# A causal convolution of 31 taps: rows copied to four shifts of 32 channels, products of 128x32 in place of 128x128 diagonals

### Which function is being tuned?

```
def conformer_conv_mixer(xn, pw1_w, pw1_b, dw_w, dw_b, ln_w, ln_b, pw2_w, pw2_b):
    h = xn @ pw1_w + pw1_b                      # 256 x 2048
    a, gate = split(h, 2, axis=-1)
    h = a * sigmoid(gate)                       # 256 x 1024
    # depthwise and causal: y[t, c] = sum over w in 0..30 of h[t - 30 + w, c] * dw_w[w, c]
    h = conv_general_dilated(h, dw_w[:, None, :], (1,), [(30, 0)],
                             feature_group_count=1024) + dw_b
    h = silu(layer_norm(h, ln_w, ln_b))
    return h @ pw2_w + pw2_b
...
x = x + conformer_conv_mixer(rms_norm_2(x, norm_mix[1]), ...)
```

### What was edited?

Tiles 3 to 7 go to TensorE whole, and tiles 0 to 2 stay on VectorE. For each of the five tiles, 16 transfers issued by SyncE copy 32 channels of HP at a shift s of 0 to 3 columns to partitions 32s of HQ, for each quarter j of the channels. A product then contracts 4 shifts x 32 channels into 32 output channels; eight products, 4 columns apart, cover 31 taps (the 32nd weight is zero), and four quarters j write to four partition ranges of one bank. The weights WQ are arranged in the router stage by 16 small products with parts of the identity and two ScalarE copies; VectorE expands them into DG during the feed-forward stage ahead of the convolution. The ScalarE diagonals are gone, eight filler products in the router stage too. Buffers are placed anew.

```diff
-SPLIT_AT = 24
-TAPS = [(f, w) for f in (5, 6, 7) for w in range(31)] + [(4, w) for w in range(SPLIT_AT, 31)]
-NDG = 16
+ON_DVE, ON_PE = (0, 1, 2), (3, 4, 5, 6, 7)
+QW = 284
...
         convc, sbc, finl = (Landed(sem(n)) for n in ("conv_landed", "sb_landed", "final_landed"))
+        quad_in = {f: Landed(sem(f"quads{f}_landed")) for f in ON_PE}
         s_out = sem("out_landed")
...
         RWB = sb("RWB", [128, 144])
+        WQ = sb("WQ", [128, 256])
...
-        HP = eight(ar(4096, 2288))
-        CA = eight(ar(6384, 2048))
-        CG = two(ar(8432, 512))
-        CQ = eight(ar(8944, 2048))
-        BO = ar(10992, 1024)
-        LR, LRR = ar(12016, 256), ar(12272, 256)
-        DG = ar(0, 128 * NDG).rearrange("p (w n) -> p w n", w=NDG)
+        HP = eight(ar(10352, 2304))
+        CA = eight(ar(12656, 2048))
+        CG = two(G2B[:, 512:1024])
+        CQ = eight(ar(4096, 2048))
+        BO = G1B
+        LR, LRR = G2B[:, 0:256], G2B[:, 256:512]
+        DG = {f: ar(4096 + 1024 * n, 1024) for n, f in enumerate(ON_PE)}
+        HQ = {f: ar(o, 4 * QW).rearrange("p (j n) -> p j n", j=4) for f, o in zip(ON_PE, (0, 1136, 2272, 9216, 0))}
...
                 sp.wait_ge(*xr.at("x", stage, 3))
+            def quads(f):
+                sp.wait_ge(*vec.at("hp", f // 2))
+                if f == 7:
+                    sp.wait_ge(*mm.at("tile_taps", 3))
+                for s in range(4):
+                    for j in range(4):
+                        sp.dma_start(HQ[f][32 * s:32 * s + 32, j, :],
+                                     HP[32 * j:32 * j + 32, f, s:s + QW]).then_inc(*quad_in[f]())
...
                     sp.dma_start(BO[0:1, :], I["conv_pw2_b_2"]).then_inc(*convc())
+                for f in {11: (3,), 13: (4, 5), 14: (6, 7)}.get(i - base["conv"], ()):
+                    quads(f)
                 if i == base["sb"] + NR + 2:
...
                 mod_late(8)
-                fill(0, 8)
+                banks.hold(pe, 6, "wq")
+                for j in range(4):
+                    for s in range(4):
+                        m = 8 if s < 3 else 7
+                        w = prm("conv_dw_w_2", 8 * s, 32 * m - 24).rearrange("p (o f) -> p f o", f=8)[:, :, 0::4]
+                        o = bank[6][32 * s:32 * s + 32, 0:256].rearrange("p (f j m) -> p f j m", f=8, j=4)
+                        x = pe.matmul(o[:, :, j, 0:m], ident[:, 32 * j:32 * j + 32], w, start=True, stop=True)
+                x.then_inc(*mm("wq"))
                 banks.hold(pe, 3, "counts")
...
                     proj_b(("conv_g", j))
-                place = {f: banks.hold(pe, b, "taps", f) for f, b in ((5, 1), (6, 2), (4, 3))}
-                place[7] = banks.next(pe, RING, "taps", 7)
+                place = {f: banks.hold(pe, b, "taps", f) for f, b in ((3, 1), (4, 2), (5, 3))}
+                place[6], place[7] = (banks.next(pe, RING, "taps", f) for f in (6, 7))
                 bs = banks.next(pe, RING, "ln_sum")
...
-                    pe.wait_ge(*(vec if f < 5 else aps).at("conv_tile", f))
-                    return pe.matmul(bank[bs][:, 0:256], ones, CA[:, f, :], start=f == 5, stop=f == 4, skip_group_check=True)
+                    pe.wait_ge(*(vec if f in ON_DVE else aps).at("conv_tile", f))
+                    return pe.matmul(bank[bs][:, 0:256], ones, CA[:, f, :], start=f == 0, stop=f == 7, skip_group_check=True)
...
-                for n, (f, w) in enumerate(TAPS):
-                    if n == 93:
-                        for done in (5, 6, 0, 1):
-                            total(done)
-                    if w == 0:
-                        pe.wait_ge(*vec.at("hp", f // 2))
-                    pe.wait_ge(*act.at("diagonal", n))
-                    x = pe.matmul(bank[place[f]][:, 0:256], DG[:, n % NDG, :], HP[:, f, w:w + 256],
-                                  start=w == (SPLIT_AT if f == 4 else 0), stop=w == 30, skip_group_check=True)
-                    if n % 4 == 3 or w == 30:
-                        x.then_inc(*mm("taps", n // 4))
-                    if w == 30:
-                        mm.also("tile_taps", f)
-                for f in (7, 2, 3, 4):
+                for f in ON_PE:
+                    pe.wait_ge(*quad_in[f].all(16))
+                    if f == 3:
+                        pe.wait_ge(*vec.at("diagonals"))
+                    for m in range(8):
+                        for j in range(4):
+                            d = DG[f][:, 256 * j + 32 * m:256 * j + 32 * m + 32]
+                            x = pe.matmul(bank[place[f]][32 * j:32 * j + 32, 0:256], d, HQ[f][:, j, 4 * m:4 * m + 256],
+                                          start=m == 0, stop=m == 7)
+                    x.then_inc(*mm("tile_taps", f))
+                    if f == 6:
+                        total(0)
+                        total(1)
+                        total(3)
+                for f in (4, 5, 2, 6, 7):
                     x = total(f)
...
                 take(2)
+                ac.wait_ge(*mm.at("wq"))
+                ac.wait_ge(*plo.at("wq"))
+                for r, m in ((slice(0, 96), 8), (slice(96, 128), 7)):
+                    to, src = (t[r, 0:256].rearrange("p (n m) -> p n m", m=8)[:, :, 0:m] for t in (WQ, bank[6]))
+                    ac.copy(to, src).then_inc(*aps("wq"))
+                banks.free(("wq",), aps)
                 modulated(0, 0)
...
-                def diagonal(n):
-                    f, w = TAPS[n]
-                    ac.mul(DG[:, n % NDG, :], ident, prm("conv_dw_w_2", 8 * w + f)).then_inc(*act("diagonal", n))
-                ac.wait_ge(*plo.at("n", "conv", 3))
-                ac.wait_ge(*act.last())
-                for n in range(NDG):
-                    diagonal(n)
                 for j in range(4):
...
-                for n in range(NDG, len(TAPS)):
-                    if n == 64 + NDG:
-                        with_bias(5)
-                        with_bias(6)
-                    if n % 4 == 0:
-                        ac.wait_ge(*mm.at("taps", (n - NDG) // 4))
-                    diagonal(n)
-                with_bias(7)
+                for f in ON_PE:
+                    with_bias(f)
                 for q in range(4):
...
                     ve.tensor_tensor(yslot(j)[1], th, f32(yslot(j)[0]), SUB).then_inc(*vlo(st, "y", j))
+                    if i == 0 and j == 0:
+                        ve.wait_ge(*aps.at("wq"))
+                    if i == 0 and 1 <= j < 6:
+                        f = ON_PE[j - 1]
+                        x = ve.tensor_tensor(DG[f].rearrange("p (n c) -> p n c", c=32),
+                                             CST[:, C_SEL:C_SEL + 32].rearrange("p (n c) -> p n c", n=1).to_broadcast(
+                                                 [128, 32, 32]),
+                                             WQ[:, 32 * f:32 * f + 32].rearrange("p (n c) -> p n c", c=1).to_broadcast(
+                                                 [128, 32, 32]), MUL)
+                        x.then_inc(*vec("diagonals"))
                     if j:
...
                 own(ve.memset(HP[:, :, 0:30], 0.0))
+                own(ve.memset(HP[:, :, 286:288], 0.0))
                 def dve_taps():
-                    for group in ((0, 1), (2, 3, 4)):
-                        for f in group:
-                            ve.tensor_scalar(CA[:, f, :], HP[:, f, 0:256], prm("conv_dw_w_2", f),
-                                             prm("conv_dw_b_2", f), MUL, ADD).then_inc(*vec())
+                    done = dict.fromkeys(ON_DVE, 0)
+                    newest = {}
+                    while True:
+                        for f in ON_DVE:
+                            w = done[f]
+                            if w == 31 or f // 2 > state["conv"]:
+                                continue
+                            if w == 0:
+                                x = ve.tensor_scalar(CA[:, f, :], HP[:, f, 0:256], prm("conv_dw_w_2", f),
+                                                     prm("conv_dw_b_2", f), MUL, ADD)
+                            else:
+                                ve.wait_ge(*newest[f])
+                                x = ve.scalar_tensor_tensor(CA[:, f, :], HP[:, f, w:w + 256],
+                                                            prm("conv_dw_w_2", 8 * w + f), CA[:, f, :], MUL, ADD)
+                            x.then_inc(*vec())
+                            newest[f] = vec.last()
+                            done[f] += 1
+                            if w == 30:
+                                vec.also("conv_tile", f)
+                        if min(done.values()) == 31:
+                            return
                         yield
-                        for w in range(1, 31):
-                            some = [f for f in group if f < 4 or w < SPLIT_AT]
-                            for f in some:
-                                ve.wait_ge(vec.sem, vec.n - len(some) + 1)
```

(15 more changed lines are left out.)

### What does the profiler show before the change?

One profiled execution on the slowest core, in us unless ns is written; L12 is line 12 of the kernel. 1 busy time (PEld: TensorE's weight loads), 2 busy tenths in 40 slices (PEclk: granted clock), 3 DMA queues, 4 the chain that ended last, 5 costly groups with the idle time before them and its releaser, 6 DMA issues.

```text
span 1957.6 us, 26577 instructions
## 1 busy us (share of the span) xinstructions
PE 1914.2 (98%) x10924; PEld 1642.2 (84%) x10924; DVE 1328.4 (68%) x1709; ACT 1057.5 (54%) x1339; POOL 4.7 (0%) x6
## 2 busy tenths in 40 slices
PE   9899999999999999999999999999999999999998
PEld 7688897788798888888987888897888898888886
DVE  3967777888875667666896665657666685657654
ACT  3437766867664556444566444555544454555442
POOL 0000000000000000000000000000000000000000
PEclk9999999999999999999999999999999999999999
DMA  8952226999945355555413656452455555445552
GB/s 299 341 191 65 66 80 226 368 320 305 320 131 183 119 172 172 199 188 190 145 53 100 201 177 210 159 168 66 150 195 182 189 192 190 130 151 194 189 199 75
DMA packets 228516, 354.82 MB, mean 181 GB/s; under 512 B 7690, under 2 KB 176427, under 8 KB 228140
## 3 DMA queue, kind: packets, MB, share of 16 engines
q1 hardware_dynamic: 227666, 352.85, 53.4%
q10 hardware_dynamic: 730, 0.27, 0.1%
HBM read 352.05 MB, written 1.05 MB: 180 GB/s over the span
## 4 chain that ended last, share of the span: by engine, by line
PE 88%; DVE 6%; ACT 3%; issue 1%; DMA 1%; SPq 0%; POOL 0%; ACTq 0%; DVEq 0%
PE bank L620 13%; PE bank L621 13%; PE bank L622 13%; PE bank L675 12%; PE bank L680 6%; PE bank L657 6%; PE bank L659 6%; PE bank L658 6%; PE bank L1316 2%; DVE wlo L2034 2%; PE bank L916 1%; ACT whi L1462 1%; PE bank L1043 1%; PE bank L893 1%; PE bank L737 1%
## 5 line engine op out<-in xcount | busy, mean ns | idle before, releaser
L2034 DVE TENSOR_TENSOR wlo<-raw,whi 128x2048 fp32r<-128x2048 f32 x282 | 643.9, 2289 | 193.7 <-ACT whi L1462 192.2
L1462 ACT CAST whi<-raw 128x2048 fp32r<-128x2048 f32 x282 | 536.1, 1907 | 161.5 <-PE bank L622 115.5
L620 PE MATMUL bank<-whi,YH 128*128 128x512 f32 x816 | 320.9, 393 | 6.0 <-DVE YL L2558 4.3
L621 PE MATMUL bank<-wlo,YH 128*128 128x512 f32 x816 | 318.5, 390 | 0.0
L622 PE MATMUL bank<-whi,YL 128*128 128x512 f32 x816 | 317.8, 389 | 0.0
L657 PE MATMUL bank<-HH,whi 128*128 128x256 f32 (+1 forms) x928 | 284.3, 306 | 1.3 <-POOL HL L2925 0.9
L658 PE MATMUL bank<-HL,whi 128*128 128x256 f32 (+1 forms) x928 | 276.8, 298 | 0.0
L659 PE MATMUL bank<-HH,wlo 128*128 128x256 f32 (+1 forms) x928 | 276.8, 298 | 0.0
L675 PE MATMUL bank<-HH,whi 128*128 128x512 f32 x1024 | 245.2, 390 | 2.4 <-DVE HH L2140 1.9
L675 PEld LDWEIGHTS bank<-HH,whi 128*128 128x128 f32 x1024 | 191.0, 188 | 44.6 <-DVE HH L2140 4.2
L620 PEld LDWEIGHTS bank<-whi,YH 128*128 128x128 f32 x816 | 153.5, 188 | 39.4 <-DVE YL L2558 6.4
(11 more groups left out here) (401 smaller groups left out, 2190.6 us busy)
## 6 DMA issues: line engine op xcount, KB each, us to landing
raw<-in_ffn_w SPq DMA_DIRECT2D x128, 1024.0 KB, 5.3
raw<-in_ret_w_in SPq DMA_DIRECT2D x48, 1024.0 KB, 5.3
ARENA<-in_w_mod SPq DMA_DIRECT2D x23, 1024.0 KB, 8.5
raw<-in_hg_w_in SPq DMA_DIRECT2D x20, 1024.0 KB, 8.4
raw<-in_ret_w_out SPq DMA_DIRECT2D x16, 1024.0 KB, 4.9
raw<-in_moe_w_gate SPq DMA_DIRECT2D x26, 512.0 KB, 5.1
raw<-in_moe_w_up SPq DMA_DIRECT2D x26, 512.0 KB, 6.1
raw<-in_moe_w_down SPq DMA_DIRECT2D x12, 1024.0 KB, 7.8
```

The source lines that it names most:

```text
L620: pe.matmul(ps, lh, rh, start=start, stop=False)
L621: pe.matmul(ps, lh, rl, start=False, stop=False)
L1462: ac.copy(whi[i % NS][:, :], raw[place[i]][:, :]).then_inc(*whi_("w", i))
L2034: ve.tensor_tensor(wlo[i % NS][:, :], raw[place[i]][:, :], f32(whi[i % NS][:, :]), SUB).then_inc(*wlv("w", i))
```

### How fast was the old version?

| what | us |
|---|---|
| time, median of 3 runs (1957.75 to 1960.36) | 1959.04 |
| the profiled execution's span | 1957.6 |
| TensorE busy | 1914.2 (98%) |
| VectorE busy | 1328.4 (68%) |
| ScalarE busy | 1057.5 (54%) |
| last projection product of the stage ends, in the trace | 983.0 |
| last gated rows written by VectorE | 984.9 |
| first sum over the tiles complete | 1029.7 |
| first product of the second projection | 1041.0 |

### Faster or slower?

The kernel needs nearly the same time, 0.31% more.

| | before | after |
|---|---|---|
| median of 10 runs each | 1958.01 us | 1964.19 us |
| lowest to highest | 1954.18 to 1960.36 | 1960.41 to 1966.94 |
| ratio after / before | | 1.0031, 95% interval 1.0021 to 1.0040 |
| the profiled execution's span | 1957.6 us | 1965.3 us |

The kernel became 0.31% slower (6.2 us), where 9 us faster was forecast; the time lies above the range. The spans of the two profiled executions differ by 7.7 us, more than the medians: that of the kernel after, timed at 1966.92 us, is one of the slowest of its ten.

A forecast was written before the change was run, and what follows sets the result against it. SyncE's 64 copy issues (26 us) were taken to bound the convolution: tile 7 near 1012 us, clock up to 3, eviction and sum 1.2, ending 1020 to 1021 instead of 1029.7; net 9 us, 1950.0 us, range 1941 to 1957.5.

The forecast's parts named there:

- What the change takes off VectorE: Convolution stage: VectorE keeps 93 taps and ends near 1008 us, which alone would give 20 us.
- side-by-side products: Convolution on TensorE: four 32-column products run together, a round costing 0.44 us, so 3.5 us a tile at full clock.
- What bounds the stage: Convolution: 64 SyncE copy issues follow the load issued at 983.2 us, so tile 7 starts near 1012 us.
- The price of one issue: SyncE's copies for the convolution: an issue steps by about 0.4 us, so 64 take 26 us, to about 1010 us.
- the strongest way to the other side: Convolution copies issue at 0.6 us or more, 64 taking over 38 us; 1963 us; chance of slower 0.08.
- The half clock: TensorE in the convolution: idling between tiles lowers the granted clock, costing up to 3 us more for tile 7.
- Its next term: End of the convolution: tile 7's eviction and sum take 1.2 us, so the sum ends near 1020 to 1021 us.
- its slower case: Convolution: copies issue at 0.6 us or more, with half clock through the variance sum; 1963 us, slower at 0.08.

### Why was the prediction wrong, and in which step?

**What the change takes off VectorE, and side-by-side products: right.** The forecast had VectorE done near 1008 us with 93 taps; it was done at 1008.6. It had four 128x32 products running in the time of one, 3.5 us a tile of 32 products; at the full clock a tile measured 3.66 us. The Trainium skill, TensorEngine Tiling (Array Packing), Key Properties, says that tiles of the array can load weights and multiply in parallel; the trace agrees: 32 products one after the other at 0.44 us, the cost of one diagonal product of the same 256 columns before, would by estimate be 14 us, and the tile took 3.66.

**What bounds the stage: right.** The forecast had TensorE waiting for 64 small copies that SyncE issues after 983 us, not for VectorE. The last of 64 copies landed at 1028.0 us, 19.4 us after VectorE had finished.

**The price of one issue: the step that failed.** The time from one copy's issue to the next on SyncE was put at 0.4 us from issues at the kernel's start, one of which stepped 0.42 us, and measured 0.67 us (21.4 us for 32). Over 64 issues that is 43 us in place of 26: tile 7 started at 1028.0 us and not at 1012, 16 us late. A forecast of 9 us faster became 6.2 us slower. Those issues at the start loaded small inputs from memory in other shapes; they were not copies between on-chip rows, and the nearest row was taken as a price, not as a lower bound. The 1 MB weight loads of the kernel before would have misled in the same way: their issues took a median of 0.37 us. The forecast itself named 0.6 us or more as the strongest way to the other side, with 1963 us for it, but the chance of slower was put at 0.08.

**The half clock: right in kind, small.** The forecast counted up to 3 us for tile 7; it took 5.07 instead of 3.66 us, so 1.4 us. Its next term, the 1.2 us for moving tile 7 out of PSUM and for the sums behind it, was too small: they took 2.4 us (1033.1 to 1035.4), since the sums of tiles 4, 5, 2 and 6 also stand behind tile 7 in TensorE's order. By chance the two misses nearly cancel. The products of the variance sum ran partly at half clock as well and took 5.4 us in place of 3.7; the forecast had that only in its slower case. What set their clock stays open: they took 3.7 us in a run whose last tile had waited for copies and 5.4 us in one whose last tile had not.

**The main cause, shown.** The changed kernel is slower because 64 copies of 36 KB are issued one after another by one sequencer at 0.67 us each, on the path to the last tile. Half of the copies of four tiles issued by ScalarE, nothing else changed, gave 1945.91 us against 1964.19. Half as many copies of twice the rows, the same bytes, gave 1942.39 us. A quarter of the bytes in the same number of copies gave 1963.10 us, and there the variance sum ran at the full clock. TensorE's clock held at 1.00 through all five tiles by idle products during the waits gave 1965.61 us. So the count of issues in one queue decides; bytes, rows and clock do not. What fills the 0.6 us of one issue no run separates. The Trainium skill, Perfetto Trace Analysis, What "DMA-bound" means, lists a track of the issuing engine that is solid with DMA slices as one of the ways to be DMA-bound, and reads the window as descriptor generation and not data movement. The runs agree: with a quarter of the bytes an issue took the same 0.591 us, and SyncE is solid from 971.1 to 1026.7 us while the transfer engines are busy for 12 to 28% of six of the nine stretches of 5 us from 985 to 1030 us.

The rest of the change cost less than 1 us in the two traces: after the stage the two kernels take 916.6 and 916.9 us, and the first projections end within 0.6 us of each other. Both differences are smaller than the spread of either kernel's runs, 6 us.

### What carries over to other kernels?

A rearrangement by many small transfers has a third price beside bytes and latency: the issues, one after another on the engine that issues them. Count them, multiply by the step of a like transfer, and lay the sum beside the time that the stage saves; here the 64 issues behind the projections are 43 us at 0.67 us each, where the taps and their sums took 46.7 us before (983.0 to 1029.7). Where they bind, widen each transfer or give part of them to an engine that is idle there: both turned 0.3% slower into 0.6 to 0.8% faster, the wider one in a form that puts half of the rows at the wrong shift and so computes other values, the split one with the same values as the kernel after.

### What did the runs show of the hardware that was not expected?

- A copy of 32 rows between places on chip occupies SyncE for a median of 0.591 us and steps mostly by 0.63 us; the longest took 1.3 to 1.7 us, depending on the run, and the mean step is 0.67. The issue of a 1 MB load in the same stretch took 0.47 or 0.58 us, against a median of 0.37 us in the kernel before. Neither a quarter of the bytes (0.591) nor twice the rows (0.597) changes it. The Trainium skill, DMA: Bandwidth & Descriptors, Anatomy of one DMA — SWDGE (gpsimd) path, puts the sequencer's dispatch at about 50 ns and calls descriptor generation small, for transfers issued through GpSimd. No run here issues these copies that way; through SyncE the measured 0.59 us holds.
- Two queues issue at the same time with hardly any slowing: 31 issues in 21.1 us on ScalarE's (median 0.617 us each) beside 32 on SyncE's (median 0.594). What rose is the time from issue to landing, from a median of 2.3 us to 4.6 and 5.1. The Trainium skill, DMA: Bandwidth & Descriptors, Rules for kernel authors, says that spreading transfers over issuing engines does not help bandwidth and only saves the sequencer's issue time. The runs agree; here the issue time stood on the path, and the split was worth 18.3 us (1964.19 - 1945.91).
- The granted clock fell from 2.4 to 1.2 GHz around waits of a few microseconds and came back late in a tile: after 2.2 us of idle ahead of tile 3, one-microsecond windows read 0.76 at 986 us, 0.50 at 987 and 988, and 1.00 at 990. After the 3.9 us ahead of tile 4 they read 0.50 from 994 to 1000. A wait alone does not tell it: after the same 2.2 us of idle, tile 3 took 3.66 us, the full-clock time, in the run with two queues and 5.35 us in the kernel after. With idle products in the waits the clock read 0.50 at 1036 and 1037 us, where TensorE had been busy since 1027.2 us but for 0.1 us.
